# Attention over 16 heads: the scores of head k+3 issued after, not before, the transposes of head k on TensorE

**Trace summary.** The page is one execution under the profiler, slowest core; times in us unless marked ns, Lnnn a source line. Parts: engine busy times, 40 slices in busy tenths (PEclk is TensorE's granted clock), DMA queues, the critical chain, the costliest instruction groups (busy, mean ns, idle before and its releaser), DMA issues. The chain is left out here.

```text
span 1804.7 us, 21002 instructions
## 1 busy us (share of the span) xinstructions
PE 1658.3 (92%) x7928; PEld 1336.8 (74%) x7928; DVE 900.9 (50%) x1092; ACT 747.7 (41%) x886; POOL 662.6 (37%) x263
## 2 busy tenths in 40 slices
PE   4999999999999799999947989988998999999996
PEld 2888888578888788888845757755875788888885
DVE  4034211771454298998954669675323445141413
ACT  4244322343343487887834242465324322121211
POOL 2421264134444422342332626453330434444441
PEclk9999999999999899999978989998999999999998
DMA  4220143112236499999841313400130222223221
GB/s 160 102 71 24 59 144 113 59 70 93 94 114 264 152 421 406 387 388 393 353 156 68 121 47 105 132 1 1 70 141 24 76 88 93 96 96 112 93 93 47
DMA packets 46594, 249.23 MB, mean 138 GB/s; under 512 B 9440, under 2 KB 10208, under 8 KB 19904
## 3 DMA queue, kind: packets, MB, share of 16 engines
q1 hardware_dynamic: 40768, 237.85, 35.8%
q0 software_dynamic: 5184, 8.40, 1.3%
q10 hardware_dynamic: 576, 2.10, 0.3%
HBM read 238.15 MB, written 14.68 MB: 140 GB/s over the span
## 5 line engine op out<-in xcount | busy, mean ns | idle before, releaser
L148 POOL TENSOR_TENSOR w_lo<-raw,w_hi 128x2048 fp32r<-128x2048 f32 x101 | 464.7, 4601 | 745.4 <-ACT w_hi L142 745.3
L227 PE MATMUL psum<-x_hi,w_hi 128*128 128x512 f32 x872 | 345.8, 397 | 25.9 <-DVE x_lo L378 15.7
L228 PE MATMUL psum<-x_lo,w_hi 128*128 128x512 f32 x872 | 342.3, 393 | 0.0
L229 PE MATMUL psum<-x_hi,w_lo 128*128 128x512 f32 x872 | 342.3, 393 | 0.0
L142 ACT ACTIVATE w_hi<-raw 128x2048 fp32r<-128x2048 f32 x101 | 193.0, 1910 | 304.0 <-PE psum L229 302.8
L1555 DVE TENSOR_TENSOR moe_lo<-moe_w,moe_hi 128x2048 fp32r<-128x2048 f32 x99 | 225.6, 2291 | 54.2 <-ACT moe_hi L1496 53.2
L227 PEld LDWEIGHTS psum<-x_hi,w_hi 128*128 128x128 f32 x872 | 165.4, 190 | 70.2 <-DVE x_lo L378 14.0
L1496 ACT ACTIVATE moe_hi<-moe_w 128x2048 fp32r<-128x2048 f32 x99 | 189.5, 1916 | 23.2 <-PE psum L229 23.2
L229 PEld LDWEIGHTS psum<-x_hi,w_lo 128*128 128x128 f32 x872 | 165.4, 190 | 34.9
L228 PEld LDWEIGHTS psum<-x_lo,w_hi 128*128 128x128 f32 x872 | 165.6, 190 | 33.9 <-issue 0.7
L424 DVE TENSOR_TENSOR res<-res,psum 128x512 f32<-128x512 f32 x56 | 38.4, 687 | 217.6 <-PE psum L229 217.6
(11 more groups left out here) (339 smaller groups left out, 2890.3 us busy)
## 6 DMA issues: line engine op xcount, KB each, us to landing
raw<-in_w_dense SPq DMA_DIRECT2D x101, 1024.0 KB, 4.8
moe_w<-in_w_moe_ahead SPq DMA_DIRECT2D x54, 1024.0 KB, 11.6
moe_w<-in_w_moe SPq DMA_DIRECT2D x48, 1024.0 KB, 10.8
yrow<-expert_rows SPq DMA_DIRECT2D x8, 512.0 KB, 10.4
res<-in_x SPq DMA_DIRECT2D x4, 512.0 KB, 5.7
decay<-in_decay SPq DMA_DIRECT2D x8, 256.0 KB, 3.8
hn_rows<-hn_tok ACTq DMA_DIRECT2D x4, 512.0 KB, 9.1
out<-res SPq DMA_DIRECT2D x4, 512.0 KB, 2.7
```

The source lines that it names most:

```text
L148: pool.tensor_tensor(w_lo[c % RING][:, :], raw[c % RING][:, :], w_hi[c % RING][:, :].bitcast(F32), ALU.subtract).then_inc(lo_ready, 1)
L227: pe.matmul(out, lh, rh, start=first, stop=False)
L228: pe.matmul(out, lh, rl, start=False, stop=False)
L229: return pe.matmul(out, ll, rh, start=False, stop=last)
```

**Old kernel.**

| what | value |
|---|---|
| median of 3 runs | 1806.43 us (1806.42 to 1806.56) |
| profiled execution, its own time | 1806.43 us |
| profiled execution, span | 1804.7 us, 21002 instructions |
| busy over the span | PE 92%, PEld 74%, DVE 50%, ACT 41%, POOL 37% |
| mean granted TensorE clock | 0.968 of full speed |
| attention heads, from the first scores to the first matmul of `out2` | 1151.0 to 1259.1 us |
| values of two heads (L2023), at the higher clock and in slower stretches | 2.3 us; 3.7 and 4.1 us |
| low part of the output of two heads on VectorE (L2045) | 688 ns, 8 times |

**Computes.**

```python
# heads 0 to 7: keys chosen by an indexer, latents as keys and values
s = (jnp.einsum('bqhc,bqkc->bhqk', ql, c_sel)
     + jnp.einsum('bqhr,bqkr->bhqk', qr, r_sel)).astype(jnp.float32) * scale
s = jnp.where(valid[:, None], s, -jnp.inf)
p = jax.nn.softmax(s, axis=-1).astype(c_sel.dtype)
return jnp.einsum('bhqk,bqkc->bqhc', p, c_sel)
...
# heads 8 to 15: three dilated windows, merged by their softmax denominators
s = jnp.einsum('bhrnqd,bhrnkd->bhrnqk', qb, kk).astype(jnp.float32) * (d ** -0.5)
s = jnp.where(mask, s, -jnp.inf)
lse = jax.nn.logsumexp(s, axis=-1)
p = jnp.exp(s - lse[..., None]).astype(v.dtype)
o = jnp.einsum('bhrnqk,bhrnkd->bhrnqd', p, vv)
```

**Modification.** In the loop of `attend_tensor`, the call `scores(k + 3)` moves from ahead of `transposes(k)` to behind `transposes(k)` and, for even k from 2, behind `values(k // 2 - 1)`. The work and all semaphores stay as they are, and so does the order on the other engines.

```diff
         for k in range(A_HEADS + 1):
-            if k + 3 < A_HEADS:
-                scores(k + 3)
             if k < A_HEADS:
                 transposes(k)
             if k >= 2 and k % 2 == 0:
                 values(k // 2 - 1)
+            if k + 3 < A_HEADS:
+                scores(k + 3)
```

**Estimate beforehand.** The prediction took a loop between TensorE and VectorE to bound the heads, becoming a 12.3 us loop that includes GpSimd. A net 4 us for the order plus 2 us for the clock made 6 us of loss: 1812 us, between 1804 and 1823.

**Effect.** New time over old: 1.0079, so slower.

The changed kernel took 1816.75 us (median of 7 runs, 1813.84 to 1822.53), against 1806.40 us for the kernel before, run beside it. Over all sixteen runs of the changed kernel (1813.80 to 1823.80 us, median 1820.20) the ratio is 1.0079, with a 95% interval of 1.0061 to 1.0097: slower by 0.8%. Its profiled execution had a span of 1819.9 us and took 1821.67 us itself, 1.5 us above the median of the sixteen; the span before was 1804.7 us.

The account below looks back on a forecast made before the run.

Parts of the forecast that it names:

- The new loop: In the heads, from one inversion of the sums to the next but one, through GpSimd, TensorE and VectorE: 12.3 us.
- About 1 us lost on each of some six pairs: In the attention heads, each of some six pairs of heads was to take about 1 us longer.
- About 2 us won in the first turns: In the first turns of the heads, where no values stand between, about 2 us were to be won.
- About 2 us for the lower clock: In the heads TensorE waits longer and its clock falls: about 3 us more per pair, taken as 2 us in all.
- Nothing downstream absorbs it: Behind the heads, nothing was to absorb the predicted loss of 6 us.
- The strongest way to the other side: Earlier transposes, clock staying high, free score buffers and skip low-clock stretches in the heads: 5 us saved, 1801 us; faster 0.10.
- 4 us for the order: In the heads, about 1 us lost on some six pairs, less about 2 us won in the first turns: net 4 us.

**Why the prediction was right in its direction and too small.**

The main cause, shown: in the changed order GpSimd's scaling, the transposes, the values, the wide scores and VectorE's softmax follow one another in one loop of two heads. That loop takes 12.46 us with TensorE kept at the higher clock; the old order, kept there in the same way, takes 11.26 us. Over all heads, with matmuls added to keep TensorE busy, the changed order took 109.37 us and the old one 100.76 us. Of these 8.6 us some 1.7 are clock: ahead of the first added matmul the granted clock was 0.92 in the one and 1.00 in the other, and the same stretch of the changed order, 22.05 us there, took 20.37 us at 1.00. So the order costs an estimated 6.9 us of the 13.35 by which the heads grew. The second cause is the lower clock, to which the changed order, with TensorE idle for longer, loses some 6.4 us more than the old one. These are single profiled executions; by the ratios to the kernel before (1.0041 and 0.9980) the two orders with TensorE kept busy lie 0.6%, some 11 us, apart over the whole kernel.

- **The new loop, predicted at 12.3 us for two heads.** Right in its members and nearly in its length: 12.46 us. Its wide scores were put at 0.79 us and took 1.07, its low part of the output at 0.7 and took 0.59. With the scores moved ahead of the values the pair fell to 10.59 us; with GpSimd's scaling cut from 384, 256 and 128 columns to 32 each it fell to 10.71 us. Taking out either member makes the kernel faster than the one before (1797.27 us, 0.9968 of it, with the scores moved; 1794.41 us, 0.9951, with part of the scaling left out).
- **Why the scores could not go earlier.** In the changed kernel's trace VectorE waited 4.79 us for the wide scores of head 9. Their PSUM place had been read since 1198.95 us, yet they started at 1211.08 us, as the values ended. The Trainium skill, "PSUM — Partial Sum Buffer", section "Engine vs sequencer instructions", says that matmuls start and complete in program order. The trace agrees: the scores stood behind the values in the program.
- **About 1 us lost on each of some six pairs.** Close: between the wide adds of heads 5 and 15, five pairs, the changed and the old order took 62.27 and 56.00 us with TensorE kept busy, 1.25 us a pair.
- **About 2 us won in the first turns.** This term failed. Up to the wide add of head 4 the changed order won 1.1 us: 22.04 against 23.14 us from the start of the heads as timed (granted clock 0.92 and 0.93), and 20.37 against 21.47 us at a granted clock of 1.00, in two runs whose code is the same up to there (the scores moved ahead of the values; the old order with added matmuls further on). By the wide add of head 5 the win was gone: the changed kernel was 2.6 us behind (30.97 against 28.36 us). The turn of head 2 already has values in it, its transposes waited 2.60 us, and they took 2.36 us at a granted clock of 0.50. With TensorE kept busy, at 1.00, the step from head 4 to head 5 took 7.57 us in the changed order and 5.22 us in the old one. So the first turns lost an estimated 1.25 us in place of winning 2.
- **About 2 us for the lower clock.** Right in kind, too small: some 6.4 us by the estimate above. A pair of the changed order took 14.05 us as timed and 12.46 with the clock at 1.00. Ten transposes took 1.28 us at a granted clock of 1.00 and 2.37 us at 0.50, and over the steady heads the clock rose to 1.00 when the waits were filled with matmuls. The Trainium skill, "TensorE: Matmul & The Clock Gate", section "What's actually happening", has it that the array is throttled unless activity releases the throttle, and that there are two levels, 1.2 and 2.4 GHz. The traces agree: the two levels are 0.50 and 1.00 of full speed here.
- **Nothing downstream absorbs it.** Right: in the two profiled executions what follows the heads took 1.02 us longer in the changed kernel, not less.
- **The strongest way to the other side, earlier transposes that keep the clock high and bring 1801 us.** It did not come about, since the new order makes TensorE wait longer rather than shorter. Even with matmuls added to keep TensorE busy (granted clock 1.00 over four pairs, 0.95 over the heads), the heads of the changed order took 109.37 us, over the 108.08 us of the kernel before, low clock and all. In another order, with the scores between the transposes and the values, the clock did stay at 1.00 over the heads, and the kernel took 1797.27 us.

The forecast was 1812 us, with a range that held the measured 1816.75 us. Its terms, 4 us for the order and 2 us for the clock, make 6 us of loss, where the medians of seven runs show 10.35 us and the ratio of 1.0079 some 14 us. The missing part is the win in the first turns that turned into a loss (the order's part is 6.9 us in place of 4) and the clock's term (6.4 us in place of 2).

**What to carry to other kernels.**

On an engine that works in program order, moving work behind a wait moves everything that depends on that work behind it too: follow the loop through all engines, from one event to the same event two heads later, and add it up before choosing the order. In this kernel the piece that another engine waits for (the scores) belonged ahead of the piece that nobody waits for soon (the values): at a granted clock of 1.00 transposes, scores, values took 10.59 us for two heads, scores, transposes, values 11.26, and transposes, values, scores 12.46 (14.05 as timed). And a longer wait on TensorE was paid twice here, since the clock fell with it; filling the waits with useless matmuls tells the two costs apart, in the stretches where the granted clock shows that they held it.

**What the runs showed of the hardware.**

The granted clock fell in stretches in which TensorE's waits look short. Over four pairs of heads, 49.79 us, the kernel before waits four times for VectorE, 1.7 us at most and 6.2 us in all, and the granted clock was 0.90. With six small matmuls in each of these waits it was 1.00 over three pairs, and the whole kernel was faster by 0.2% (ratio 0.9980, 0.9965 to 0.9994), though nobody reads what they compute.

A gain in the heads did not reach the end whole in two executions. In the two profiled executions of the changed order with the scores ahead of the values and with TensorE kept busy, what follows the heads took 551.1 and 551.3 us, against 545.6 in the kernel before. A stretch of 22 us, the same distance behind the heads, of the kernel before and then of the order with the scores ahead of the values:

```profile
1347.11:1369.11 22.00, 18.23 (x81) 13.83 (x80) 8.56 (x12) 8.77 (x21) 4.51 (x1) 1.00 0.25 93
```

```profile
1332.47:1354.47 22.00, 18.24 (x74) 15.01 (x73) 5.25 (x7) 8.08 (x19) 4.83 (x2) 0.84 0.28 96
```

TensorE is as busy in both stretches, and does fewer matmuls in the second (74 against 81) at the granted clock of 0.84. The code there is the same. Why the clock fell in one and not in the other was not settled; these are single executions, and the runs of the order with the scores ahead of the values alone spread from 1790.19 to 1807.97 us.
